# Two halves of an attention step's band laid over each other, 128 columns a head

**Profile.** The page is one execution under the profiler, slowest core; times in us unless marked ns, Lnnn a source line. Parts: engine busy times, 40 slices in busy tenths (PEclk is TensorE's granted clock), DMA queues, the critical chain, the costliest instruction groups (busy, mean ns, idle before and its releaser), DMA issues.

```text
span 2814.3 us, 53884 instructions; the slowest of 8 cores (2798.6 to 2814.3 us)
## 1 busy us (share of the span) xinstructions
PE 2678.1 (95%) x18106; PEld 1501.1 (53%) x18176; DVE 1628.9 (58%) x3982; ACT 985.6 (35%) x2750; POOL 151.5 (5%) x286
## 2 busy tenths in 40 slices
PE   6999999998999999999999999999999999999997
PEld 5644444444446555555444755555544666666543
DVE  2255555566782556555578355555667545655568
ACT  2133334343332333433342233434333333443320
POOL 0000000000000000000000000000000000000000
PEclk9999999999999999999999999999999999999999
DMA  7433333335344333333433544444352454444433
GB/s 213 80 53 67 59 56 62 59 53 136 134 127 101 61 68 61 68 61 68 91 132 135 115 70 76 68 76 70 67 151 107 136 89 83 76 79 82 98 129 122
DMA packets 60379, 256.21 MB, mean 91 GB/s; under 512 B 6992, under 2 KB 12560, under 8 KB 47616
## 3 DMA queue, kind: packets, MB, share of 16 engines
q0 software_dynamic: 43680, 145.18, 30.8%
q1 hardware_dynamic: 14976, 101.10, 9.9%
q10 hardware_dynamic: 1456, 6.49, 0.7%
HBM read 356.19 MB, written 45.78 MB: 143 GB/s over the span
## 4 chain that ended last, share of the span: by engine, by line
PE 78%; DVE 10%; DMA 5%; issue 3%; ACT 2%; DVEq 0%; POOL 0%; ACTq 0%; POOLq 0%
PE ps L456 53%; PE ps L564 13%; PE ps L688 3%; PE ps L488 2%; PE ps L517 2%; DMA sb_bufB<-ck 2%; DMA sb_bufA<-ck 2%; PE ps L501 2%; DVE sb_scr L1065 2%; DVE sb_scr L1069 2%; DMA sb_wbuf<-win 2%; ACT sb_scr L803 1%; PE ps L587 1%; PE ps L658 1%; DVE sb_scr L1054 1%
## 5 line engine op out<-in xcount | busy, mean ns | idle before, releaser
L456 PE MATMUL ps<-sb_bufA,sb_wbuf 128*128 128x480 bf16 (+7 forms) x4858 | 916.9, 346 | 6.7 <-DMA sb_wbuf<-win 4.1
L456 PE MATMUL ps<-sb_bufB,sb_wbuf 128*128 128x432 bf16 (+7 forms) x4862 | 825.4, 328 | 3.0 <-DVE sb_bufA L1045 2.9
L456 PEld LDWEIGHTS ps<-sb_bufA,sb_wbuf 128*128 128x128 bf16 x4864 | 459.4, 98 | 411.9 <-issue 16.2
L456 PEld LDWEIGHTS ps<-sb_bufB,sb_wbuf 128*128 128x128 bf16 x4864 | 458.6, 98 | 329.2 <-issue 10.5
L731 ACT ACTIVATE sb_Sp<-sb_Sp,sb_negm 128x257 f32<-128x257 f32 x608 | 304.8, 503 | 662.5 <-DVE sb_negm L914 662.5
L909 DVE SCALAR_TENSOR_TENSOR sb_Sp<-sb_dm,ps 128x256 f32<-128x256 bf16 x608 | 226.7, 413 | 54.0 <-PE ps L488 52.8
L739 ACT COPY sb_PTsb<-ps 128x512 bf16<-128x512 bf16 x304 | 176.2, 580 | 183.2 <-PE ps L501 180.4
L1119 POOL DMA_DIRECT2D sb_wbuf<-win x208 | 110.3, 530 | 2370.6 <-PE ps L456 1606.0
L914 DVE TENSOR_REDUCE sb_negm<-sb_Sp 128x2 f32<-128x514 f32 x304 | 209.2, 688 | 44.9 <-ACT sb_Sp L727 15.9
L564 PE MATMUL ps<-sb_wres,sb_bufB 128*128 128x512 bf16 x933 | 222.3, 386 | 8.6 <-DVE sb_bufB L1104 6.9
L894 DVE TENSOR_SCALAR sb_Pb<-sb_Sp,sb_rden 128x256 bf16<-128x256 f32 x608 | 187.9, 351 | 54.9 <-DVE sb_rden L890 53.2
(11 more groups left out here) (173 smaller groups left out, 2265.3 us busy)
## 6 DMA issues: line engine op xcount, KB each, us to landing
sb_wbuf<-win POOLq DMA_DIRECT2D x208, 512.0 KB, 5.7
sb_wres<-wout POOLq DMA_DIRECT2D x48, 512.0 KB, 8.7
xres<-sb_bufA SPq DMA_DIRECT2D x20, 1024.0 KB, 4.4
sb_bufB<-xres SPq DMA_DIRECT2D x18, 1024.0 KB, 5.2
sb_bufA<-xin SPq DMA_DIRECT2D x11, 1024.0 KB, 5.9
xres<-sb_bufB SPq DMA_DIRECT2D x10, 1024.0 KB, 4.4
sb_bufA<-xres SPq DMA_DIRECT2D x9, 1024.0 KB, 5.1
y<-sb_bufB SPq DMA_DIRECT2D x8, 1024.0 KB, 3.9
```

The costliest lines, as they stand in the source:

```text
L456: ins = h.matmul(ps[bank][:, 0:n], lhsT=w[:, kc, :], rhs=hcols(l, kc, s, n), start=(kc == 0), stop=(kc == 15))
```

**Starting point.**

- time, median of 3 runs: 2816.82 us (2811.33 to 2905.08)
- profiled execution: 2816.03 us, span of its slowest core 2814.3 us
- granted TensorE clock, per core: 0.985 to 0.988
- busy share PE / DVE / ACT / POOL: 95% / 58% / 35% / 5%
- chain that ended last, by engine: PE 78%, DVE 10%, DMA 5%, issue 3%, ACT 2%

**Reference program.**

```python
def prompt_window_attention(q, k, v, sinks):
    ...
    kk, vv = banded(k), banded(v)            # [previous block, own block]
    i = jnp.arange(BLOCK)[:, None]
    r = jnp.arange(2 * BLOCK)[None, :]
    dist = BLOCK + i - r
    mask = (dist >= 0) & (dist < WINDOW) & (k_pos >= 0)     # BLOCK = WINDOW = 128
    o = sink_attention(qp, kk, vv, dist, mask, sinks)

def sink_attention(q, k, v, dist, mask, sinks):
    s = jnp.einsum('...qkgd,...skd->...kgqs', q, k) * scale
    s = jnp.where(mask, s - slopes * dist, NEG_INF)
    m = jnp.maximum(s.max(-1, keepdims=True), sink)
    p = jnp.exp(s - m)
    denom = p.sum(-1, keepdims=True) + jnp.exp(sink - m)
    return jnp.einsum('...kgqs,...skd->...qkgd', p / denom, v)
```

**Change tried.** For each query the keys of the window are those of the previous block behind the query's index and those of its own block up to it, so in each of the 128 columns exactly one of the two halves of the band is not masked. After the bias VectorE takes the elementwise maximum of the two halves into 128 columns a head. The row maximum, the exponential with its sum, the normalisation and the transposes work on these 128 columns (and the sink's column), so that a step has two transposes in place of four. The eviction of the transposes moves from ScalarE to VectorE: it reads the 256 transposed columns twice and multiplies them by a 0/1 table `tri`, which spreads them again over the two halves, 512 columns for the product with the values, which stays as it was. The table is loaded once.

```diff
-        Pb = [sb("Pb%d" % i, [128, 2, 256], BF16) for i in range(2)]
+        Pb = [sb("Pb%d" % i, [128, 2, 128], BF16) for i in range(2)]
+        tri = sb("tri", [128, 2, 128], BF16)
 ...
 # TensorE, item T
                         for ee in range(2):
-                            for sc in range(2):
-                                ins = h.transpose(out=ps6h[:, (ee * 2 + sc) * 128:(ee * 2 + sc + 1) * 128],
-                                                  in_=Pb[i % 2][:, ee, sc * 128:(sc + 1) * 128], identity=identb[:, :])
+                            ins = h.transpose(out=ps6h[:, ee * 128:(ee + 1) * 128], in_=Pb[i % 2][:, ee, :],
+                                              identity=identb[:, :])
                         ins.then_inc(sems["pt_psum"], 1)
 ...
 # ScalarE, items S and T
-                            h.activation(out=Sp[r][:, ee, :], in_=Sp[r][:, ee, :], func=AF.Exp,
+                            h.activation(out=Sp[r][:, ee, 128:257], in_=Sp[r][:, ee, 128:257], func=AF.Exp,
                                          bias=st_negm[r][:, ee:ee + 1], scale=1.0,
                                          accum_out=st_den[r][:, ee:ee + 1]).then_inc(sems["exp_done"], 1)
-                    elif kind == "T":
-                        _, c, bi, i = item
-                        gs = steps0 + i
-                        e.wait_ge("pt_psum", gs + 1)
-                        e.wait_ge("pv_done", gs - 1 if i >= 2 else steps0)
-                        h.copy(out=PTsb[i % 2][:, :, :, :],
-                               in_=ps6h[:, 0:512].rearrange("p (e s q) -> p e s q", e=2, s=2)).then_inc(sems["pt_sbuf"], 1)
 ...
 # VectorE, normalisation and items S and T
-                        h.tensor_scalar(out=Pb[r][:, ee, :], in0=Sp[r][:, ee, 0:256],
+                        h.tensor_scalar(out=Pb[r][:, ee, :], in0=Sp[r][:, ee, 128:256],
 ...
+                        e.wait_ge("biased", 2 * gs + 2)
+                        h.tensor_tensor(out=Sp[r][:, :, 128:256], in0=Sp[r][:, :, 0:128], in1=Sp[r][:, :, 128:256],
+                                        op=ALU.max).then_inc(sems["merged"], 1)
                         e.wait_ge("sink_col", gs + 1)
-                        e.wait_ge("biased", 2 * gs + 2)
-                        h.tensor_reduce(out=st_negm[r][:, :], in_=Sp[r][:, :, :], axis=AX.X, op=ALU.max,
+                        e.wait_ge("merged", gs + 1)
+                        h.tensor_reduce(out=st_negm[r][:, :], in_=Sp[r][:, :, 128:257], axis=AX.X, op=ALU.max,
                                         negate=True).then_inc(sems["neg_max"], 1)
 ...
+                    elif kind == "T":
+                        _, c, bi, i = item
+                        gs = steps0 + i
+                        e.wait_ge("const_pool", 16 * 3)
+                        e.wait_ge("pt_psum", gs + 1)
+                        e.wait_ge("pv_done", gs - 1 if i >= 2 else steps0)
+                        h.tensor_tensor(out=PTsb[i % 2][:, :, :, :],
+                                        in0=ps6h[:, 0:256].rearrange("p (e s q) -> p e s q", e=2, s=1).broadcast_to(
+                                            [128, 2, 2, 128]),
+                                        in1=tri[:, :, :].unsqueeze(1).broadcast_to([128, 2, 2, 128]),
+                                        op=ALU.mult).then_inc(sems["pt_sbuf"], 1)
 ...
 # host
+    later = (np.arange(128)[:, None] > np.arange(128)[None, :]).astype(f32)
+    tri = np.concatenate([later, 1.0 - later], axis=1)
```

More of the change, by code:

```diff
@@ L277 @@
      "state_dma", "v_new", "qs_done", "conv_dve", "conv_act", "conv_smp", "conv_mixed", "ucol_done",
-     "scores", "sink_col", "biased", "neg_max", "exp_done", "recip", "p_done", "pt_psum", "pt_sbuf", "pv_done",
+     "scores", "sink_col", "biased", "merged", "neg_max", "exp_done", "recip", "p_done", "pt_psum", "pt_sbuf", "pv_done",
      "gated",
@@ L311, in build_program @@
     cmd = din("cmask", [128, 512])
+    trid = din("tri", [128, 256])
     identd = din("ident", [128, 128])
@@ L904, in _ @@
                         tbl = bi if bi <= 4 else 0
-                        e.wait_ge("const_pool", 16 * 2)
+                        e.wait_ge("const_pool", 16 * 3)
                         e.wait_ge("p_done", 2 * (gs - 2) + 2 if gs >= 2 else 0)
@@ L1122, in _ @@
                     h.dma_start(out=cmask[:], in_=cmd[:, :]).then_inc(sems["const_pool"], 16)
+                    h.dma_start(out=tri[:], in_=trid.rearrange("p (s q) -> p s q", s=2)).then_inc(sems["const_pool"], 16)
                 if i % 4 == 3 and i // 4 < NRES:
@@ L1314 @@
             "dm": np.ascontiguousarray(dmt.reshape(128, 5 * 256)), "dms": dms,
-            "cmask": cm, "ident": ident,
+            "cmask": cm, "ident": ident, "tri": tri,
         })
```

**After the run.** Run time stayed within half a per cent, up by 0.29%.

The changed kernel takes 2823.33 us (median of 18 runs, from 2817.94), the kernel before 2814.31 us in the same comparison (from 2810.48). The ratio is 1.0029, with a 95% interval of 1.0021 to 1.0038: slower by 0.3%, where 1.1% less was forecast. Runs in which the cores of one die ran at a lower clock are left out of every ratio, but not of the medians, which they raise by up to 3 us.

The account below looks back on a forecast made before the run. The prediction took TensorE to set the pace where the change acts; -59 us of transposes, +22 of eviction wait and +6 lost in waiting steps gave -31 us, so 2,784 us, 2,752 to 2,818 in 8 of 10 cases.

Parts of the forecast that it names:

- half of the transposes' busy time: On TensorE, 608 of 1,216 transposes go at 97 ns each, saving 59 us.
- 6 us of that lost in steps that wait: In the 32 head-pair steps where TensorE waits for biased scores, the 0.2 us saved is lost: 6 us.
- The eviction behind the convolution's chain: On VectorE, the eviction stands between convolution chain and gating once a head pair: 32 x 0.69 = 22 us more wait.
- the other side: After each convolution, VectorE delays projections' bank releases, 2.2 us a head pair: 70 us new waits against 59 saved, 2,828 us.
- The maximum: On VectorE, the added elementwise maximum costs about 0.42 us a step; the reduction over half loses 0.27 us.
- 173 were forecast: VectorE's net added work, +0.57 us a step, 173 us in all, to about 1,800 us, still below TensorE.

**Why the prediction was wrong.**

The main cause: two transposes fewer a step save 22 us, not the 59 forecast, and moving the eviction of the transposed probabilities from ScalarE to VectorE puts these back as waits of TensorE, with 5.25 more stretches a core at the lower clock on top. With two transposes fewer alone (one half of the probabilities left out) the kernel took 22 us less (0.9923); with the eviction moved to VectorE alone, the gaps of TensorE between projection stretches (from the end of one to the start of the next, over a step of attention) grew by 19.4 us and the mean span by 20.7; together the gaps come out even (225.6 before, 225.9 after) and the mean span of the cores is 6.8 us longer. The clock's part came with both together: with the eviction moved alone the clock fell 14.6 times a core, against 14.0 before and 19.25 with the whole change. Why, stays open.

- **The step that failed first: half of the transposes' busy time, 59 us.** The forecast divided the busy time of the transposes by their number, 97 ns each. But a group of four is 0.39 us long and a group of two 0.28: 55 ns for each transpose, and some 0.17 us that stay when two of four go. These overlap the projection ahead: in the timelines below the transposes start 0.16 us before it ends. The gap of a normal step shrank from 0.60 to 0.49 us, 33 us in all. (The Trainium skill, page "TensorE: Matmul & The Clock Gate", section "Wait — 56ns, not 53.3ns?", gives 55.6 ns from start to start for 128 columns at the full clock; this trace, with 55 ns, agrees.)
- **The second: 6 us of that lost in steps that wait.** It is 10 us, measured with two transposes fewer alone, where VectorE's work was unchanged: what the gaps hold over the normal one (their median) rose from 49.9 to 60.0 us, 7 us of it in the steps after the convolution's chain, the ten or so operations that VectorE does once in each head pair.
- **The eviction behind the convolution's chain was seen, and its size was twice too large.** The forecast put 0.69 us there 32 times, 22 us. The eviction took 0.42 us. In the steps after the chain the gap beyond the normal one grew from about 1.2 to 1.75 us, near 18 us in all, but 7 of these come without the eviction, from the transposes alone; the eviction's part is 11. Putting it into the 1.68 us in which VectorE waits for ScalarE amid the chain shortened the gaps by 10.0 us.
- **What was left to the other side: VectorE late in further steps.** The forecast gave it a path through the release of projection banks and left it out of the sum. It came, by another path: the projections themselves stood 4.9 us for VectorE before and 5.5 after. In the first two layers many steps have a single projection group between them rather than two or three. In the kernel before, one such step of the first layer reads (start, duration):

```profile
531.69 3.31 PE L456 MATMUL ps<-sb_bufA,sb_wbuf 128*128 128x464 bf16 x16
534.84 0.39 PE L501 MATMUL ps<-sb_identb,sb_Pb 128*128 128x128 bf16 x4
...
535.60 6.66 PE L456 MATMUL ps<-sb_bufA,sb_wbuf 128*128 128x480 bf16 x32
```

  and after, in the same step, the transposes stand for the eviction of the step before:

```profile
534.52 3.31 PE L458 MATMUL ps<-sb_bufA,sb_wbuf 128*128 128x464 bf16 x16
538.18 0.27 PE L502 MATMUL ps<-sb_identb,sb_Pb 128*128 128x128 bf16 x2 [0.35 <-DVE sb_PTsb L924]
...
539.27 6.65 PE L458 MATMUL ps<-sb_bufA,sb_wbuf 128*128 128x480 bf16 x32
```

  From projection to projection that is 3.91 us before and 4.75 after. There are 14 such waits, 0.80 us over the normal gap in the first layer and 1.07 in the second, 13 us in all; about 10 of them are the eviction's, for with it back on ScalarE the same steps lose 4. VectorE in these steps:

```profile
527.23 0.41 DVE L924 TENSOR_TENSOR sb_PTsb<-ps,sb_tri 128x512 bf16<-128x512 bf16 x1
532.42 0.42 DVE L924 TENSOR_TENSOR sb_PTsb<-ps,sb_tri 128x512 bf16<-128x512 bf16 x1
...
534.93 0.48 DVE L888 TENSOR_SCALAR sb_Pb<-sb_Sp,sb_rden 128x128 bf16<-128x128 f32 x2
536.28 0.65 DVE L1110 SCALAR_TENSOR_TENSOR sb_scr<-sb_scr,ps 128x480 f32<-128x480 f32 x1 [0.86 <-ACT sb_scr L836]
...
537.61 0.42 DVE L924 TENSOR_TENSOR sb_PTsb<-ps,sb_tri 128x512 bf16<-128x512 bf16 x1
```

  VectorE's operations of one step take 2.99 us end to end (from the eviction at 532.42 to the end of the normalisation at 535.41), then it stands 0.86 us for ScalarE's work on the gate projection, and VectorE's two operations on that projection take some 1.3 more. From one eviction to the next that is 5.19 us, in a step that TensorE passes in 3.9 where it doesn't wait. So VectorE falls back by 1.3 us a step until TensorE stands for it. VectorE's share of 62% over the span doesn't show this.
- **The maximum was rightly costed** (427 ns against 0.42 us, with 0.27 us less for the reduction; in all VectorE's busy time grew by 105 us, where 173 were forecast), and it isn't the cause: with it in place and the eviction back on ScalarE, without the 0/1 table, the kernel took 2798.44 us, 0.9934 of before.
- **The clock was not in the sum.** After some of the longer waits the granted clock falls to the lower level and the projections that follow run slower: 7.70 us for 32 matmuls that take 6.0. The mean span grew by 6.8 us while the gaps grew by 0.3, and the projections between the gaps by 7.7 us. With the eviction moved into VectorE's wait amid the chain the count of such stretches went from 19.25 back to 14.6 a core, and the span shrank by 6 us more than the gaps did.

The sum as measured: -33 us from normal steps; +33 us of waits (10 that two transposes fewer bring by themselves, 11 for the eviction behind the chain, 10 for it in steps with a single group, 2 elsewhere); and the rest, about 6.5 us, at the lower clock. The forecast had -59, +6 and +22, and neither the single groups nor the clock.

**What to carry to other kernels.**

Price the removal of an instruction from a bound engine by the change of the gap it sits in (count the start-to-start distance within its group), not by the group's busy time over its count, and take away what is saved in steps that wait for another engine. Before moving work to an engine that is "only 60% busy", look at where its queue is late: an operation that others wait for, put behind a long chain in an in-order queue, is as late as the chain, whatever its own length. If it must go there, put it where that engine itself waits for another; here that reordering alone was worth 17 us and turned 0.3% slower into 0.3% faster.

**What the runs showed of the hardware.**

- VectorE evicts 512 bfloat16 columns from PSUM, multiplied by a bfloat16 table, in 418 ns; its maximum over 256 float32 columns takes 427 ns, and ScalarE's copy of the same 512 columns took 580 ns before. The forecast had scaled from float32 operations. (The Trainium skill, page "Vector Engine (DVE) Microarchitecture Reference", section "5.1 Performance modes — why throughput varies by op and dtype", says that a two-tensor operation gives two results a cycle if both sources and the destination are 2-byte types with an innermost step of 1; the two durations agree with it.)
- A wait of 1.22 us at the transposes was followed by a mean granted clock of 0.61 over 4 us, in which the projections lost 1.7 us; at the same place, with the eviction in VectorE's wait amid the chain and a wait of 1.08 us at the scores, the clock stayed at 1.00. Of the seven waits behind a chain in the middle of the second layer (1.22 to 1.45 us, core 4) three were followed by such a stretch and four were not; what decides it was not tried.
